# One encoder block on one core: the first half of a step's projection products moved ahead of the value products

## The diff under test

In both loops over the attention steps, the call that issues the first half of the step's projection products stands directly behind the scores, ahead of the value products, in place of behind them. TensorE's other calls, and the order of work on the other engines, stay as they were.

```diff
             for s in range(NAS):
                 scores(s)
+                project_part(s, 0)
                 if s >= 2:
                     values(s - 2)
-                project_part(s, 0)
                 if s >= 1:
                     turn_exps(s - 1, (0, 1))
                 project_part(s, 1)
...
             for s in range(NAS, STEPS):
                 scores(s)
+                project_part(s, 0)
                 if s - 2 >= NAS:
                     values(s - 2)
-                project_part(s, 0)
                 if s - 1 >= NAS:
                     turn_exps(s - 1, (0, 1))
                 project_part(s, 1)
```

## The program it belongs to

```python
h = rms_norm(x, mix_norm_w)
proj = einsum('btd,de->bte', h, w_in)             # 6 x 512 columns
qa, ka, va, qd, kd, vd = split(proj, 6, axis=-1)
ya = neighbourhood_attention(qa, ka, va, ...)     # 8 heads x 64, a window of rows and columns
yb = diff_attention(qd, kd, vd, ...)              # 4 heads, two softmaxes each, all keys
x = x + einsum('bte,ed->btd', concat([ya, yb]), w_out)
x = x + expert_choice_ffn(rms_norm(x, ffn_norm_w), ...)   # 16 experts
y = rms_norm(x, final_norm_w)
```

## Where the time went without the edit

| | before |
|---|---|
| time, median of 3 runs | 2974.78 us (2973.51 to 2976.5) |
| the profiled execution | 2972.94 us |
| its span in the profile | 2971.2 us |
| TensorE busy in the span | 2755.2 us (93%) |
| VectorE, ScalarE, GpSimd busy | 1963.5, 1727.9, 932.3 us |
| mean granted TensorE clock | 0.972 |

### Profiler output for the unedited kernel

How to read it: one execution, slowest core, us unless ns; L and a number is a source line. 1 busy time by engine, 2 the same in 40 slices (tenths; PEclk the granted TensorE clock), 3 DMA queues, 4 the chain that set the end, 5 groups by cost and what they waited for, 6 DMA issues and landing times.

```text
span 2971.2 us, 55065 instructions
## 1 busy us (share of the span) xinstructions
PE 2755.2 (93%) x23414; PEld 2562.8 (86%) x23414; DVE 1963.5 (66%) x2201; ACT 1727.9 (58%) x2605; POOL 932.3 (31%) x695
## 2 busy tenths in 40 slices
PE   3999999997795499999999999999999999999994
PEld 3877798775674499999999999999999999999994
DVE  3332224565335787787787877878878778787784
ACT  2166623555211276676676776766767667676673
POOL 1204210112210143253342533534325334243242
PEclk9999999998897699999999999999999999999997
DMA  6411010102234388888878988888788888898885
GB/s 170 105 34 48 25 51 28 37 30 70 99 142 170 106 310 286 309 297 297 313 272 307 327 282 303 298 299 313 270 325 309 297 308 277 307 318 286 308 290 193
DMA packets 353598, 654.80 MB, mean 220 GB/s; under 512 B 25223, under 2 KB 80647, under 8 KB 352839
## 3 DMA queue, kind: packets, MB, share of 16 engines
q1 hardware_dynamic: 341291, 606.41, 58.0%
q0 software_dynamic: 12064, 44.87, 5.3%
HBM read 615.82 MB, written 39.62 MB: 221 GB/s over the span
## 4 chain that ended last, share of the span: by engine, by line
PE 84%; ACT 5%; DVE 5%; issue 2%; DMA 2%; POOL 1%; SPq 0%; POOLq 0%; DVEq 0%; ACTq 0%
PE S L878 28%; PE OG L878 14%; PE S L881 13%; PE OG L881 7%; PE S L581 3%; PE S L582 3%; PE S L583 3%; PE PT L576 2%; ACT E L1076 2%; PE OG L581 2%; PE OG L583 2%; PE OG L582 2%; DMA va_st<-in_w_in_dram 1%; PE S L641 1%; PE OG L678 1%
## 5 line engine op out<-in xcount | busy, mean ns | idle before, releaser
L1592 DVE TENSOR_TENSOR wl<-stg,wh 128x2048 bf16<-128x2048 f32 (+1 forms) x544 | 1235.5, 2276 | 347.3 <-ACT wh L1190 347.2
L1190 ACT ACTIVATE wh<-stg 128x2048 fp32r<-128x2048 f32 (+1 forms) x544 | 1011.0, 1862 | 215.5 <-PE S L881 141.3
L1851 POOL TENSOR_TENSOR hx<-hh,hx 128x320 fp32r<-128x320 f32 x176 | 403.2, 2291 | 993.0 <-ACT hx L1234 993.0
L878 PE MATMUL S<-X,wh 128*128 128x320 f32 x3760 | 592.4, 312 | 1.4 <-DVE X L1597 1.2
L878 PEld LDWEIGHTS S<-X,wh 128*128 128x128 f32 x3760 | 555.8, 188 | 3.2 <-DVE X L1597 1.3
L878 PE MATMUL S<-hx,wh 128*128 128x320 f32 x1892 | 320.0, 315 | 0.0
L878 PE MATMUL OG<-X,wh 128*128 128x320 f32 x1872 | 298.9, 312 | 0.0
L881 PE MATMUL S<-Xb,wl 128*128 128x160 bf16 x3760 | 290.0, 233 | 0.0
L878 PEld LDWEIGHTS S<-hx,wh 128*128 128x128 f32 x1892 | 280.0, 188 | 0.9
L878 PEld LDWEIGHTS OG<-X,wh 128*128 128x128 f32 x1872 | 277.1, 188 | 0.8
L881 PEld LDWEIGHTS S<-Xb,wl 128*128 128x128 bf16 x3760 | 258.9, 98 | 12.0
(11 more groups left out here) (255 smaller groups left out, 4409.8 us busy)
## 6 DMA issues: line engine op xcount, KB each, us to landing
stg<-in_w_gate_dram SPq DMA_DIRECT2D x80, 2048.0 KB
stg<-in_w_up_dram SPq DMA_DIRECT2D x80, 2048.0 KB, 10.9
stg<-in_w_down_dram SPq DMA_DIRECT2D x64, 2048.0 KB, 12.7
stg<-in_w_down_dram SPq DMA_DIRECT2D x32, 1536.0 KB, 9.5
stg<-in_w_gate_dram SPq DMA_DIRECT2D x16, 1024.0 KB
stg<-in_w_up_dram SPq DMA_DIRECT2D x16, 1024.0 KB, 5.6
w_st<-in_w_in_dram SPq DMA_DIRECT2D x20, 512.0 KB, 3.7
yt<-mixed SPq DMA_DIRECT2D x10, 512.0 KB, 3.9
```

The costliest lines, as they stand in the source:

```text
L878: pe.matmul(out, w, x, start=first, stop=False, skip_group_check=True)
L1190: act.activation(piece_conv(wh, g), piece_stage(g), ACT.Copy).then_inc(rounded, 1)
L1592: dve.tensor_tensor(piece_conv(wl, g), piece_stage(g), piece_conv(wh, g).bitcast(F32), ALU.subtract).then_inc(split, 1)
L1851: pool.tensor_tensor(hx[:, f, CT:2 * CT], hh[:, :, :], hx[:, f, 0:CT].bitcast(F32), ALU.subtract).then_inc(hidden_ready, 1)
```

## Expected

TensorE was taken as the bound in attention steps carrying projection work. Waits made against waits removed gave +8 us in neighbourhood and +2 in differential steps, about +10 us: 2985 us, between 2976 and 2994.

## Measured

New time over old: 1.005, so close to no change.

With the change the kernel takes 2989.62 us (median of 6 runs, 2983.49 to 2993.18) against 2974.22 us before (6 runs, 2970.49 to 2977.18): it is slower by the factor 1.005, 95% interval 1.0037 to 1.0064. The span of the profiled execution is 2986.0 us, 14.8 more than before, at a mean granted TensorE clock of 0.973 (before 0.972).

What follows compares the result with a forecast made beforehand.

Steps and rivals of the forecast that it cites:

- New waits in the neighbourhood steps: Projection waits for VectorE's low part at five of six chunk ends: about 0.5 us each, 10 us in four jobs.
- The old waits for ScalarE in the same steps: Later waits for ScalarE in the neighbourhood steps that begin a chunk; claimed to take about 2 us back.
- New waits in the differential steps: Projection waits at four chunk ends per job, 0.5 to 1.2 us each: about 10 us in three jobs.
- old waits removed: Differential stage: values' waits for exponentials and waits before turns mostly disappear under the projection, about 8 us.
- The whole sum lies on the path: All of about +10 us delays the kernel, since the expert stage starts when TensorE is through.
- The way to the other side: ScalarE and VectorE evict chunks sooner, new waits shrink to a third, removed 8 us remain: 2972 us; faster 0.10.
- No product is added: TensorE's attention steps: 1.4 us of projection only moves ahead of the values, so waits removed stand against waits made.

## Looking back

### Why the prediction was right, and where its size was off

The main cause of the slowdown is a wait that the old order had hidden. The projection is made in chunks of up to 512 columns in one PSUM bank. ScalarE rounds a finished chunk out of the bank, and VectorE then takes the low part, the rest that the rounding left; only then is the bank free for the first product of the next chunk. The value products used to cover that; with the projection directly behind the scores TensorE waits, 11.8 us in the four neighbourhood jobs and 11.3 us in the three differential ones. Against them stand old waits for ScalarE's copies and VectorE's exponentials, of which the new order removes 3.4 and 9.2 us. With the bank freed by ScalarE's read instead, and the changed order kept, the kernel took 2977.6 us against 2989.6 with the change and about 2975 without it; the same release in the old order changed nothing (2975.5 us). (Both kernels leave the low parts out.)

The prediction was 2985 us in a range of 2976 to 2994; measured were 2989.6. It added waits made to waits removed, +8 us in the neighbourhood steps and +2 in the differential ones; measured were +13.9 and +1.9. Point by point (t = 0 to 9 are the steps of a job):

- *New waits in the neighbourhood steps, sized by subtracting the start of the value products from the end of the low part, about 10 us.* Right: 11.8 us. The single waits came out as the subtraction plus a short handover: 0.41 us for a forecast 0.34, 0.78 for 0.69. The old waits for ScalarE in the same steps, put at 2 us, gave back 3.4. The net of the waits, 8.4 us, met the forecast of 8.
- *New waits in the differential steps, about 10 us, against about 8 us of old waits removed.* Right: 11.3 against 9.2. The stage took 1.94 us more, as forecast. That it came so close is partly luck, for the single waits were put at 0.5 to 1.2 us and ran from 0.19 to 1.59. Inside a job the pieces moved: the step t = 3 got 0.95 us shorter, but a chunk ends there, and ScalarE and VectorE did not get through with it sooner, so that in two jobs of three the next step waited 1.47 us where the subtraction gives 0.50.
- *The whole sum lies on the path.* Right: the last attention job keeps its length within 0.03 us, and the first expert product starts 13.9 us later.
- *The way to the other side: the chunk is evicted sooner, and the new waits shrink to a third.* It did not come. In the neighbourhood steps that begin a chunk, the low part ends as long behind the first scores as before (1.60 us at t = 4, 1.32 at t = 9, in both traces within 0.01); in the differential steps t = 4 of two jobs it ends 2.98 us behind them in place of 2.08.
- *No product is added, so the sum is waits against waits.* This step failed; it is the 5.5 us by which the neighbourhood stage (+13.9 us) exceeds its waits (+8.4). The steps without a wait show 2.8 us of it directly; the rest is a subtraction. In the old order the projection stood between the value products and the turns (transposes), and there were three changes of the array's form from one kind of product to the next in a step (64 rows for the scores, 64 columns for the values, the full 128 by 128 for the rest); in the new one the values stand between two stretches on the full array, which makes four. Neighbourhood steps with value products and without any wait grew by 0.12 to 0.21 us. With only the steps changed that go on with a begun chunk, just those steps grew, by 0.12 to 0.15 us. With the half projection ahead of the scores in the same steps, which brings the number of changes back to three, a step (t = 6) took 6.43 us against 6.60 behind them and 6.46 before. In the differential steps, where values, projection and turns all use the full array, the steps without a wait (t = 0, 1 and 6) differ by at most 0.06 us. So the extra time goes with the values' place between full-array products; why the array pauses there no run shows.

The Trainium skill states in "TensorEngine Tiling (Array Packing)", section "Key Properties", that a change of the tiling mode drains TensorE. The traces fit that sentence, though they do not show the mode that a product ran in: going from one of these kinds of products to another shows an idle gap ahead of the weight load, 0.12 to 0.37 us on the loading side where no wait stands, and a step with one such change more took about 0.15 us longer.

### What to carry to other kernels

Before filling a gap with work moved from a place nearby, ask what that place was covering: here the value products covered the freeing of a single PSUM bank, and only steps that begin a new chunk need the cover. The move can be made just where it waits for nothing: limited to the steps that go on with a begun chunk it gave 2971.2 us, 0.9989 of the time before (0.9979 to 0.9999, so hardly clear of no change), where the full change gave 1.005. When an order is changed on a TensorE that is the bound, count the changes of array form too; they show in no wait of the groups, only in the length of steps that do not wait.

### What the runs showed of the hardware

One more alternation between value products on 64 columns and products on the full 128 by 128 array costs about 0.15 us per step, and by subtraction 5.5 us over four jobs (6.4 with the bank freed early). No semaphore shows in it, and the value products keep their recorded duration (281 ns in the mean; the turns behind them go from 272 to 279). The row that betrays it is the weight load's idle time put down to issue, 0.36 us between projection and values and 0.17 us between values and turns.
